# Reordered RWKV preparation and mixer, with GpSimd's work of the preparation moved to VectorE and ScalarE

## What was changed

In `out_projection` with four chunks the slots are counted as used half way instead of at the end. In the mixer the first four units take their columns from both first chunks, so that units 0 to 2 each give value and gate of one tile, and the taps of a tile start as soon as it is multiplied. In the preparation GpSimd's block is gone: VectorE does the rate products and the key sums, ScalarE the key copy; TensorE's and ScalarE's programs are put in another order.

```diff
--- before.py
+++ after.py
@@ -885,8 +885,13 @@
                 block_product(nc, d, X, B22, True).then_inc(p3_mm, 1)
                 if u + 1 < UNITS:
                     p2(u + 1)
-            pe.wait_ge(p3_mm, UNITS)
-            pe.sem_inc(W.used, chunks)
+                if chunks == 4 and u == TT // 2:
+                    pe.wait_ge(w_sums, 8)
+                    pe.wait_ge(p3_mm, TT // 2)
+                    pe.sem_inc(W.used, chunks)
+            if chunks == 2:
+                pe.wait_ge(p3_mm, UNITS)
+                pe.sem_inc(W.used, chunks)
 
         @block.vector
         def _(dve):
@@ -1656,15 +1661,19 @@
     mu0, mu1 = M.p("mu_prev"), M.p("mu_next")
     own = M.small[:, 32:32 + RT]
     PAIRS, RW0 = 10, 4
-    WHAT = ((("value", 2), ("gate", 0)), (("gate", 1), ("gate", 2)), (("value", 0), ("value", 1)),
-            (("query", 0), ("query", 1)))
+    WHAT = tuple((("value", j), ("gate", j)) for j in range(CT)) + ((("query", 0), ("query", 1)),)
+    PLACE = (((1, 2), (0, 1)), ((1, 3), (0, 2)), ((0, 0), (0, 3)), ((1, 0), (1, 1)))
 
     def blocks(q):
 
-        w = slot_view(M, (n0 + q // 2) % 2, KD, 512)
-        at = 2 * (q % 2 if q // 2 != 1 else 1 - q % 2)
-        a, b = (slice((at + j) * P, (at + j + 1) * P) for j in range(2))
-        return w[:, 0:4, a], w[:, 4:8, a], w[:, 0:4, b], w[:, 4:8, b]
+        if q < RW0:
+            (ca, a), (cb, b) = PLACE[q]
+        else:
+            ca = cb = q // 2
+            a, b = 2 * (q % 2), 2 * (q % 2) + 1
+        wa, wb = (slot_view(M, (n0 + x) % 2, KD, 512) for x in (ca, cb))
+        a, b = (slice(x * P, (x + 1) * P) for x in (a, b))
+        return wa[:, 0:4, a], wa[:, 4:8, a], wb[:, 0:4, b], wb[:, 4:8, b]
 
     def banks(q):
         return [bank(M, 4 * (q % 2) + j) for j in range(4)]
@@ -1694,7 +1703,9 @@
         @block.tensor
         def _(pe):
             def p1(q):
-                if q % 2 == 0:
+                if q == 0:
+                    W.wait(pe, n0 + 1)
+                if q == 0 or q >= RW0 and q % 2 == 0:
                     W.wait(pe, n0 + q // 2)
                 if q >= 2:
                     pe.wait_ge(first, q - 1)
@@ -1706,9 +1717,11 @@
                 S1, S2, S3, S4 = WS
                 T1, T2, T3, T4 = TS
                 a, b, c, d = banks(q)
-                if q + 1 < PAIRS:
+                if q == RW0:
+                    p1(q)
+                if q + 1 < PAIRS and q + 1 != RW0:
                     p1(q + 1)
-                if q >= 2 and q % 2 == 0:
+                if q == RW0 - 1 or q >= RW0 and q % 2 == 0:
                     pe.wait_ge(p3_mm, q)
                     pe.sem_inc(W.used, 1)
                 pe.wait_ge(w_sums, 4 * q + 2)
@@ -1764,7 +1777,9 @@
             def weight_sums(q):
                 a11, a12, a21, a22 = blocks(q)
                 S1, S2, S3, _ = WS
-                if q % 2 == 0:
+                if q == 0:
+                    W.wait(dve, n0 + 1)
+                if q == 0 or q >= RW0 and q % 2 == 0:
                     W.wait(dve, n0 + q // 2)
                 if q:
                     dve.wait_ge(p5_mm, q)
@@ -1806,12 +1821,14 @@
             nc.vector.tensor_scalar(own, own, -1.0, 1.0, ALU.mult, ALU.add).then_inc(ready, 1)
             dve.wait_ge(ready, 5)
 
-            todo = [(k, a) for k in range(CONV_K) for a in range(CT)]
-
-            def some_taps(n):
+            count = [0] * CT
+
+            def some_taps(n, ready=CT):
 
                 for _ in range(n):
-                    conv_tap(nc, M, dve, taps, *todo.pop(0))
+                    a = min(range(ready), key=lambda j: count[j])
+                    conv_tap(nc, M, dve, taps, count[a], a)
+                    count[a] += 1
 
             for q in range(PAIRS):
                 a, b, c, d = banks(q)
@@ -1820,32 +1837,32 @@
                     some_taps(1)
                     shift(2 * (q - RW0 - 1))
                     shift(2 * (q - RW0 - 1) + 1)
-                elif q == RW0 - 1:
-                    dve.wait_ge(first, RW0 - 1)
-                    dve.wait_ge(mixed, 5 * (RW0 - 1))
-                    dve.wait_ge(done, 2)
-                    for j in range(CT):
-                        mid = M.u[:, j, CPAD:CPAD + T]
-                        tt(mid, mid, val[:, j, :], ALU.mult).then_inc(glu, 1)
-                    dve.wait_ge(glu, CT)
-                ahead = (2, 2, 3, 2) if q >= RW0 else (2, 3, 4, 4) if q == RW0 - 1 else (0, 0, 0, 0)
+                elif 1 <= q < RW0:
+                    dve.wait_ge(first, q)
+                    dve.wait_ge(mixed, 5 * q)
+                    dve.wait_ge(done, q)
+                    mid = M.u[:, q - 1, CPAD:CPAD + T]
+                    tt(mid, mid, val[:, q - 1, :], ALU.mult).then_inc(glu, 1)
+                    dve.wait_ge(glu, q)
+                ready_tiles = min(q, CT)
+                ahead = (0, 0, 0, 0) if q == 0 else (3, 3, 4, 2) if q <= RW0 else (2, 2, 3, 1)
                 dve.wait_ge(kept, q + 1)
                 dve.wait_ge(p6_mm, q + 1)
                 tt(u2, u2, b, ALU.add).then_inc(mixed, 1)
-                some_taps(ahead[0])
+                some_taps(ahead[0], ready_tiles)
                 dve.wait_ge(p7_mm, q + 1)
                 dve.wait_ge(mixed, 5 * q + 1)
                 tt(u3, u2, c, ALU.add).then_inc(mixed, 1)
-                some_taps(ahead[1])
+                some_taps(ahead[1], ready_tiles)
                 dve.wait_ge(p5_mm, q + 1)
                 dve.wait_ge(mixed, 5 * q + 2)
                 tt(u3, u3, d, ALU.add).then_inc(mixed, 1)
                 if q + 1 < PAIRS:
                     weight_sums(q + 1)
-                some_taps(ahead[2])
+                some_taps(ahead[2], ready_tiles)
                 dve.wait_ge(p4_mm, q + 1)
                 tt(out(q, 1, 0), u2, c, ALU.add).then_inc(mixed, 1)
-                some_taps(ahead[3])
+                some_taps(ahead[3], ready_tiles)
                 dve.wait_ge(p3_mm, q + 1)
                 dve.wait_ge(mixed, 5 * q + 4)
                 tt(u2, u2, d, ALU.add).then_inc(mixed, 1)
@@ -1853,7 +1870,7 @@
                     last_weight_sum(q + 1)
             shift(RT - 2)
             shift(RT - 1)
-            some_taps(len(todo))
+            some_taps(CT * CONV_K - sum(count))
             for a in range(CT):
                 dve.wait_ge(taps[a], CONV_K)
 
@@ -2000,30 +2017,39 @@
                                             rhs=sq[:, a, half * 512:(half + 1) * 512], start=True, stop=True)
                 last.then_inc(ssq, 1)
             rank_up(1, 0)
+            pe.wait_ge(c_root, CT)
+            scores(0)
             rank_up(1, 1)
-            pe.wait_ge(c_root, CT)
             for n in range(6):
-                for k in (2 * n, 2 * n + 1):
-                    if 0 <= k - 2 < TT:
-                        turn(k - 2)
-                    if k < TT:
-                        scores(k)
-                    if 0 <= k - 3 < TT:
-                        output(k - 3)
-                    if k == TT:
-                        pe.wait_ge(ex, AH * TT)
-                        channel_sum([M.conv[:, a, :] for a in range(CT)]).then_inc(cn_mean, 1)
-                    if k == TT + 2:
-                        pe.wait_ge(cn_sq, CT)
-                        pe.wait_ge(cn_cen, CT)
-                        channel_sum(cn_tiles).then_inc(cn_var, 1)
-                    if 1 <= k < 7:
-                        store_item(k - 1)
+                k = 2 * n
+                if 0 <= k - 3 < TT:
+                    output(k - 3)
+                if 1 <= k < 7:
+                    store_item(k - 1)
+                if 0 <= k - 1 < TT:
+                    turn(k - 1)
+                if k + 1 < TT:
+                    scores(k + 1)
+                if k == TT:
+                    pe.wait_ge(ex, AH * TT)
+                    channel_sum([M.conv[:, a, :] for a in range(CT)]).then_inc(cn_mean, 1)
+                if 0 <= k - 2 < TT:
+                    output(k - 2)
+                if k + 1 < 7:
+                    store_item(k)
                 if n + 2 < 6:
                     pe.wait_ge(item_cp, min(2 * n + 1, 6))
                     rank_up(n + 2, 0)
+                if 0 <= k < TT:
+                    turn(k)
+                if k + 2 < TT:
+                    scores(k + 2)
+                if k == TT:
+                    pe.wait_ge(cn_sq, CT)
+                    pe.wait_ge(cn_cen, CT)
+                    channel_sum(cn_tiles).then_inc(cn_var, 1)
+                if n + 2 < 6:
                     rank_up(n + 2, 1)
-            output(TT - 1) if 2 * 6 - 1 - 3 < TT - 1 else None
             for p in range(CT):
                 pe.wait_ge(bo, 1 + p)
                 pe.wait_ge(aa, 6)
@@ -2058,6 +2084,8 @@
                 if n >= 2:
                     act.wait_ge(stored[2][n % 2], 16 * (n // 2))
                 act_(T6, T2, ACT.Exp, scale=DECAY_SCALE).then_inc(ex_r, 1)
+                if n < CT:
```

(39 more changed lines are left out.)

## The computation

```python
h = rms_norm_2(x, norm_mix_g[l])
p = h @ w_in[l]
q, pc, pr = jnp.split(p, [ATT_WIDTH, ATT_WIDTH + 2 * CONV_WIDTH], axis=-1)
mem_n = rms_norm_2(mem, norm_mem_g[l])
o_att = memory_cross_attention(q, mem_n, w_mk[l], w_mv[l])
o_conv = conformer_conv(pc, ...)
o_rwkv = rwkv7_bidirectional(pr, ...)

def conformer_conv(pc, conv_w, conv_b, ln_g, ln_b):
    val, gate = jnp.split(pc, 2, axis=-1)
    u = val * jax.nn.sigmoid(gate)
    u = lax.conv_general_dilated(u, ...) + conv_b        # depthwise, 31 taps
    ...                                                  # layer norm and silu

def rwkv7_bidirectional(pr, ...):
    pf = token_shift_centred(pr, shift_mu)               # p + mu0*(prev-p) + mu1*(next-p)
    r, k, v, wdf, wdb, adf, adb, gd = jnp.split(pf, cuts, axis=-1)
    kk = heads(k * k_k)
    kk = kk * lax.rsqrt(jnp.sum(kk * kk, axis=-1, keepdims=True) + L2_EPS)
    for d, (wd, ad) in enumerate(((wdf, adf), (wdb, adb))):
        w = jnp.exp(-DECAY_SCALE * jax.nn.sigmoid(decay_w0[d] + jnp.tanh(wd) @ decay_up[d]))
        a = jax.nn.sigmoid(iclr_a0[d] + ad @ iclr_up[d])
        k_d = heads(k * (1.0 + (a - 1.0) * k_a))
        ys = wkv7_scan(r_tm, tm(heads(w)), tm(k_d), v_tm, kk_tm, tm(heads(a)), reverse=(d == 1))
        outs.append(jnp.moveaxis(ys, 0, 1))
        bonuses.append(jnp.sum(r_h * k_d * r_k32, axis=-1, keepdims=True) * v_h)
    ...
```

## Baseline

| | before |
|---|---|
| median of 3 runs | 4167.41 us (4165.17 to 4169.3) |
| profiled execution, its own time | 4165.39 us |
| its span in the trace | 4163.6 us |
| TensorE busy | 3721.6 us (89%) |
| VectorE busy | 1954.7 us (47%) |
| ScalarE busy | 800.6 us (19%) |
| GpSimd busy | 145.5 us (3%) |

### Profiler output for the unedited kernel

The page is one execution under the profiler, slowest core; times in us unless marked ns, Lnnn a source line. Parts: engine busy times, 40 slices in busy tenths (PEclk is TensorE's granted clock), DMA queues, the critical chain, the costliest instruction groups (busy, mean ns, idle before and its releaser), DMA issues. The chain is left out here.

```text
span 4163.6 us, 50828 instructions
## 1 busy us (share of the span) xinstructions
PE 3721.6 (89%) x21926; PEld 2385.5 (57%) x21926; DVE 1954.7 (47%) x2597; ACT 800.6 (19%) x1086; POOL 145.5 (3%) x168
## 2 busy tenths in 40 slices
PE   7999999899999999989969936799997739999996
PEld 3444478445667776667844413688886724444442
DVE  4334444324677777764446967555554450000001
ACT  2000000212444434440020134101101200000001
POOL 0000000000000000000000001011110000000000
PEclk9999999999999999999989956799998859999998
DMA  3011120200000000002021012411001327878775
GB/s 133 31 51 51 41 81 0 101 36 31 31 31 31 31 31 31 16 21 101 1 116 41 21 31 86 144 40 40 21 21 72 125 97 274 329 287 324 308 307 217
DMA packets 83413, 393.63 MB, mean 95 GB/s; under 512 B 17936, under 2 KB 45840, under 8 KB 64656
## 3 DMA queue, kind: packets, MB, share of 16 engines
q1 hardware_dynamic: 78608, 373.91, 23.3%
q0 software_dynamic: 4608, 16.78, 1.5%
HBM read 344.00 MB, written 46.66 MB: 94 GB/s over the span
## 5 line engine op out<-in xcount | busy, mean ns | idle before, releaser
L1212 PE MATMUL ps<-sb_ht,sb_ring 128*128 128x512 f32 x1024 | 444.5, 592 | 3.4 <-PEq L154 3.1
L2854 PE MATMUL ps<-sb_zt,sb_scr 128*128 128x512 f32 x1024 | 442.3, 592 | 1.1 <-ACT sb_scr L2918 1.1
L516 PE MATMUL ps<-sb_scr 128*128 128x256 f32 (+1 forms) x1248 | 408.5, 483 | 0.0
L2854 PEld LDWEIGHTS ps<-sb_zt,sb_scr 128*128 128x128 f32 x1024 | 194.5, 190 | 245.8 <-issue 244.4
L1212 PEld LDWEIGHTS ps<-sb_ht,sb_ring 128*128 128x128 f32 x1024 | 193.3, 190 | 241.6 <-issue 241.6
L516 PEld LDWEIGHTS ps<-sb_scr 128*128 128x128 f32 x1248 | 237.1, 190 | 161.9 <-issue 143.5
L516 PE MATMUL ps<-sb_ht,sb_scr 128*128 128x512 f32 (+1 forms) x736 | 273.6, 518 | 0.0
L516 PE MATMUL ps<-sb_ht,sb_ring 128*128 128x512 f32 x544 | 250.7, 606 | 16.6 <-PEq L154 16.6
L1315 PEld LDWEIGHTS ps<-sb_ring,sb_ht 128*128 128x128 f32 x2048 | 231.2, 192 | 7.7 <-issue 7.7
L2854 PE MATMUL ps<-sb_ring,sb_scr 128*128 128x512 f32 x512 | 226.9, 596 | 8.3 <-DMA sb_ring<-in_expert_gate 5.7
L2944 DVE TENSOR_SCALAR sb_scr<-ps,sb_par 128x1024 f32<-128x1024 f32 x16 | 20.5, 1284 | 449.1 <-PE ps L2854 449.1
(11 more groups left out here) (437 smaller groups left out, 5650.4 us busy)
## 6 DMA issues: line engine op xcount, KB each, us to landing
sb_ring<-in_expert_gate SPq DMA_DIRECT2D x32, 2048.0 KB, 14.2
sb_zt<-in_expert_up SPq DMA_DIRECT2D x32, 2048.0 KB, 18.2
sb_zt<-in_expert_down SPq DMA_DIRECT2D x32, 2048.0 KB, 7.6
sb_ring<-in_hgrn_heads SPq DMA_DIRECT2D x16, 1536.0 KB, 6.8
sb_ring<-in_pool_in SPq DMA_DIRECT2D x8, 2048.0 KB, 8.1
sb_zt<-rwkv_operands SPq DMA_DIRECT2D x16, 768.0 KB, 4.8
sb_ring<-in_mix_in SPq DMA_DIRECT2D x5, 2048.0 KB, 8.7
sb_scr<-in_x SPq DMA_DIRECT2D x16, 512.0 KB, 7.7
```

The source lines that it names most:

```text
L516: last = nc.tensor.matmul(out, lhsT=lhs[:, k, :], rhs=rhs[:, k, :], start=k == 0 and not add, stop=k == kt - 1, skip_group_check=add)
L1212: last = nc.tensor.matmul(M.ps[:, unit, half * 512:(half + 1) * 512], lhsT=w[:, k, cols], rhs=M.ht[:, k, half * 512:(half + 1) * 512], sta ...
L2854: last = nc.tensor.matmul(M.ps[:, unit, j * 512:(j + 1) * 512], lhsT=lhs[:, k, :], rhs=ww[:, k, :], start=k == 0, stop=k == KD - 1)
```

## Forecast, written ahead of the run

TensorE paces the mixer's units, but in the three changed stretches it is not what ends last. 25 + 26 + 7 = 58 us off 4167 gives 4109, plus 3 us allowance 4112 us; range 4096 to 4132 us.

## Timing with the edit

The edit saved 1.5% of the run time.

| | before | changed |
|---|---|---|
| median | 4168.35 us (4165.17 to 4171.04, 4 runs) | 4107.64 us (4097.83 to 4109.01, 4 runs) |
| profiled execution, its own time | 4165.39 us | 4107.63 us |
| its span in the trace | 4163.6 us | 4105.8 us |
| TensorE busy | 3721.6 us (89%) | 3720.8 us (91%) |
| VectorE busy | 1954.7 us | 1946.0 us |

The ratio of changed to before is 0.985, with a 95% interval of 0.9833 to 0.9867: the change is faster by 1.5%. TensorE's work is the same; what went is time in which it stood still.

The account below looks back on a forecast made before the run.

Parts of the forecast that it names:

- 25 us in the mixer: Mixer: 36 taps move to units 1 to 3, none left behind the loop; 25 us go, TensorE hardly waits.
- 26 in the preparation: Preparation: GpSimd's work moved and scores ordered earlier, 26 us less including the cost of ScalarE's copies.
- 7 at the norm ahead of the mixer: Norm waiting for memory rows: early slot release keeps 4 MB of weights from running ahead, 7 us less.
- 20 us of VectorE operations made slow beside GpSimd: Preparation: subtraction and small copy get quick without GpSimd, about 4.2 us in each of three rounds, about 20 in all.
- 10 us of moved ones: Preparation: nine operations of 1.14 us come to VectorE, about 10 us added.
- three rounds of 33.7 us shortened to about 27: Preparation: scores placed between the two weight-rank products should shorten a 33.7 us round to about 27 us.
- some 5 us at the start: Start of the preparation: earlier key roots bring some 5 us.
- The 3 us for chained taps and a colder clock: Allowance added to the sum: 3 us for chained taps and the cold clock of a shorter stretch.
- The strongest rival: Waits only change their releaser; nine VectorE operations and three ScalarE copies, about 14 us, lie bare: 4181 us; slower given 0.02.

## Looking back

### Why the prediction was right, and which of its terms stood in for another

The forecast was 4112 us, with 4096 to 4132 as the range; the kernel takes 4107.64 us. The sum was 25 us in the mixer, 26 in the preparation and 7 at the norm ahead of the mixer. In the traces these are 24.9, 26.4 and 6.3 us, 57.6 against 58. The main cause of the gain is thus two reorderings of about equal weight, the taps in the mixer and the order of the preparation, with 11 to 12 us by the traces from the earlier release of the weight slots. Taking GpSimd out of the preparation, which the title names, is worth nothing measurable on top of them.

That the whole came out so near is in part luck. The prediction left out 5.9 us of gain in the first part of the program, and it left out losses of 1.4, 0.3 and 4.1 us in other stages; in the traces the two cancel, and 57.8 us are left.

**The mixer, right.** The step said that 21 taps, 25.20 us, ran after everything else because only the later units were filled with taps, and that TensorE would hardly notice 12 more in each early unit. Before, VectorE waited up to 5.65 us for single products in the early units; now it works there, and the mixer is 251.25 us long instead of 276.14. With only the mixer put back into the changed kernel, the mixer took 276.02 us, and the kernel was 22.8 us slower by medians and 25.2 us by the spans. TensorE's pause ahead of the preparation fell from 37.41 to 12.04 us, and inside the mixer it waited 0.30 us. Chained taps on one tile cost 5.24 instead of 4.87 us for four, and that stayed in VectorE's slack.

**The preparation: the size right, the make-up wrong.** The step counted 20 us of VectorE operations made slow beside GpSimd as saved and 10 us of moved ones as added, three rounds of 33.7 us shortened to about 27, and some 5 us at the start. Its 26 us are not a sum of these: with the slow and moved operations inside the shorter rounds they give 25 us, with them counted apart 35 us less ScalarE's copies. The slow operations are real. Beside GpSimd's product the subtraction took 3.32 us, without it 1.22 to 1.23 us, and a copy of 8 columns 2.27 instead of 0.17 us; over the preparation VectorE's busy time fell from 139.21 to 129.43 us. The Trainium skill ("SBUF — State Buffer", "SBUF: two separate sides") says that VectorE and GpSimd have one shared port pair, held for a whole instruction, and that a VectorE operation with two SBUF inputs needs it against a GpSimd one that reads SBUF; the trace agrees, with the 2.35 us product on GpSimd and 2.1 us more on the subtraction. But what an engine's faster work is worth hangs on who is waited for next:

- With the old order and GpSimd idle, the preparation was 9.87 us shorter than before (195.67 against 205.54), just the 20 less 10 us, and the kernel took 4119.87 us. There VectorE's work lay on the chain of each round, between waits of 11 us for scores.
- With the new order and GpSimd as before, it was 27.16 us shorter (178.38 us), and the kernel took 4105.49 us.
- With both, which is the changed kernel, 26.45 us shorter (179.09 us), and the kernel took 4107.64 us. The two do not add: 9.87 and 27.16 would be 37. The last two are not to be told apart, as the preparation with the very same code took 178.92 to 180.80 us in other traces.

The new order was tried as one piece. How much of it is TensorE's order (scores between the two weight-rank products instead of behind both) and how much ScalarE's (roots of the key norms ahead of the second round's sigmoids) and the wait that VectorE no longer has ahead of its first scan is open.

Before, VectorE waited for scores three times, 33.5 us in all. In the new order it waits up to twice a round. Those waits add up to 24.2 us in the changed kernel and to 14.1 us with GpSimd's work put back. VectorE's busy time is 129.43 and 139.42 us in these two. So the 10 us of quicker work came back as 10 us of waiting. ScalarE's timeline of the changed kernel in the round ahead of the score wait at 2459.50 us shows what it waits for:

```profile
2446.63 1.11 ACT L2077 ACTIVATE sb_scr<-ps,sb_par 128x1024 f32<-128x1024 f32 x1 [3.70 <-PE ps L1944]
2447.76 1.28 ACT L2082 ACT_TABLE_LOAD   x1
2449.06 1.06 ACT L2082 ACTIVATE sb_ring<-sb_ring 128x1024 f32<-128x1024 f32 x1
2450.02 1.04 ACT L2083 ACTIVATE sb_ht<-sb_scr 128x1024 f32<-128x1024 f32 x1
2450.97 1.04 ACT L2086 ACTIVATE sb_ht<-sb_scr 128x1024 f32<-128x1024 f32 x1
2451.91 1.04 ACT L2088 ACTIVATE sb_scr<-sb_ring 128x1024 f32<-128x1024 f32 x1
2452.86 0.46 ACT L2097 ACTIVATE sb_ring<-ps,sb_small 128x256 f32<-128x256 f32 x1
...
2454.66 1.03 ACT L2105 ACTIVATE sb_ring<-ps 128x1024 f32<-128x1024 f32 x1
```

A rate sigmoid, a table load, three exponentials, the key copy (L2088, new on this engine), four softmax exponentials and a copy follow one another with no gap, and TensorE then waits for the last of them:

```profile
2455.83 1.94 PE L1983 MATMUL ps<-sb_con,sb_ring 128*128 128x128 f32 x8 [6.87 <-ACT sb_ring L2105]
```

TensorE waits 6.87 us here, then makes the turn and the scores that VectorE waits for. The chain of this round goes through ScalarE, and the key copy put 1 us more on it; a kernel without that copy alone was not run. In the last two rounds there are no scores to wait for, and there the saved time went into the 5.95 us wait for the channel sum: from VectorE's last score maximum to the recurrence it is 55.77 us now and 55.59 us before. So the whole gain lies ahead of that point: 8.1 us until the second score maximum (51.48 to 43.36 us from the preparation's start), where the step had some 5 us (there VectorE's first scan waited 13.67 us for sums of squared keys, and 1.93 us now), and 18.5 us in the three rounds behind it, where the step had about 20. The rounds are 27.2, 28.7 and 24.1 us long where they were 31.1, 33.7 and 33.7.

**The release of the slots: right where it was seen, and missed once.** The step said that the memory rows land late, 10.9 us, because 4 MB of weights run ahead of them, and gave 7 us; they land after 4.6 us now, and the stage is 6.3 us shorter. It did not say that the same code runs behind the first projection. There the stores of the norm landed after 14.4 us and land after 5.5 us now, the barrier waits for them, and the next projection starts 5.94 us earlier. With the slots released at the projections' end again, in both places, and nothing else put back, both were as before (10.8 and 14.5 us) and the mixer started 13.1 us later; the kernel's median was 7.9 us higher, its profiled span 12.7 us. So the trace's 11 to 12 us are not confirmed by the medians, only that the release pays. The Trainium skill ("DMA: Bandwidth & Descriptors", "Queues, rings and completion order") says that each DMA engine takes the descriptors of a ring in order; the trace agrees, in that a 512 KB load behind two of 2 MB on the one issuing queue took 10.9 us and without them 4.6 us.

**What came off again.** The changed kernel is 62.2 us ahead when the recurrence starts and 57.8 us at the end. Of the loss 4.1 us lie between the experts' norm and the end, in code that did not change: 866.0 us before, 870.1 us in the changed kernel, and 868.8 to 871.3 us in the traces of the four kernels that have one part of it put back. TensorE's mean granted clock in the experts is 0.98 before and in the changed kernel. It is not settled whether this belongs to the change. Chance may be much of it: the one trace of the kernel before is of a run 3 us under its median (4165.39 against 4168.35), that of the changed kernel lies on its median, and by medians the gain is 60.7 us and not 57.8.

**The 3 us for chained taps and a colder clock, in neither place.** The chained taps stayed in slack, and the granted clock rose: from 0.94 to 0.98 over the mixer and from 0.67 to 0.71 over the preparation, where TensorE's busy time fell from 118.39 to 115.39 us. That a guess of 3 us stands beside a loss of 4.1 us elsewhere is luck.

**The strongest rival, out.** It had the waits change their releaser only, with 14 us of moved work lying bare, 4181 us. But the waits for scores became shorter, 24.2 us instead of 33.5, and the preparation did too, by 26.45 us; what VectorE took over cost no time that can be measured (179.09 against 178.38 us).

### What to carry to other kernels

When two engines slow each other, first find what the slowed engine waits for next: a wait of several microseconds right behind the slow operation can swallow what a quicker operation saves, and here it was a different order on the engine that is waited for that shortened the round. Work behind a loop, while other units of it have idle gaps on the same engine, is worth a new order of what becomes ready first. A prefetch of megabytes issued at a stage's end delayed the small loads and stores of the next stage. Where the rest of the stage no longer reads the slots, releasing them earlier frees those transfers; here the projection itself grew by no more than 0.6 us (203.13 to 203.68 us, from the first load of its rows to the memory rows). It is worth checking every place where the same helper runs.

### What the runs showed that was not expected

What taking GpSimd away saves, 9.87 us in the old order, fell to nothing in the new one (179.09 us without GpSimd, 178.38 us with it), although VectorE's operations were just as slow beside GpSimd there, 3.33 us instead of 1.22. The convolution's taps cost 5.24 us for four in a chain on one tile against 4.87 us for four that take turns on three tiles, 0.09 us each.
